# Attention units of one branch and two heads instead of one head and two branches

## The diff under test

A unit is now one branch of a pair of heads. Head r of the pair uses partitions 64r to 64r + 63 of queries and keys in its score product, 64 rows instead of 128. The value products take the two heads in turn for each block of keys; their outputs lie in PSUM partitions 0 to 63 and 64 to 127. The numbers of units, of products and of their columns stay as they are. VectorE and ScalarE work on two heads of one branch where they worked on two branches of one head, in blocks of the same size, and the gates are read accordingly. The layout of keys and its zeros stay as they are.

```diff
@@ -661,21 +661,23 @@
                     ins = pe.transpose(ps[:, 4 + t % 2, q * P:(q + 1) * P], pc[:, t, q * P:(q + 1) * P], ident)
                 ins.then_inc(sem("pc_tr"), 1)
 
-            units = [(t, h) for t in range(NT) for h in range(HEADS)]
+
+            units = [(t, pr, b) for t in range(NT) for pr in range(PAIRS) for b in range(2)]
 
             def scores(n):
 
-                t, h = units[n]
+                t, pr, b = units[n]
                 if n >= 2:
 
                     pe.wait_ge(sem("exp_done"), n - 1)
-                for b in range(2):
-                    ins = pe.matmul(ps[:, 2 * (n % 2) + b, 0:(t + 1) * P], qT[:, h // 2, t * P:(t + 1) * P],
-                                    ktz[:, b, h // 8, h % 2, 0:(t + 1) * P], start=True, stop=True)
+                for r in range(2):
+                    rows = slice(64 * r, 64 * r + 64)
+                    ins = pe.matmul(ps[:, 2 * (n % 2) + r, 0:(t + 1) * P], qT[rows, pr, t * P:(t + 1) * P],
+                                    ktz[rows, b, pr // 4, r, 0:(t + 1) * P], start=True, stop=True)
                 ins.then_inc(sem("scores"), 1)
 
             def prob_transposes(n):
-                t, h = units[n]
+                t = units[n][0]
 
                 pe.wait_ge(sem("prob_ready"), n + 1)
                 if n:
@@ -688,21 +690,19 @@
 
             def weighted_values(n):
 
-                t, h = units[n]
-                pr, r = n // 2, h % 2
+                t, pr, b = units[n]
                 bank = 6 + pr % 2
                 pe.wait_ge(sem("probT"), n + 1)
-                if r == 0:
-                    if pr >= 2:
-
-                        pe.wait_ge(sem("oT_ready"), pr - 1)
-                    quad, half = h // 4, (h // 2) % 2
-                    pe.matmul(ps[:, bank, 0:P], vcbd[:, h // 8, half * P:(half + 1) * P], pcT[:, t, quad, :],
+                if b == 0:
+                    if n >= 4:
+
+                        pe.wait_ge(sem("oT_ready"), n // 2 - 1)
+                    pe.matmul(ps[:, bank, 0:P], vcbd[:, pr // 4, (pr % 2) * P:(pr % 2 + 1) * P], pcT[:, t, pr // 2, :],
                               start=True, stop=False, skip_group_check=True)
-                for b in range(2):
-                    for j in range(t + 1):
-                        ins = pe.matmul(ps[r * 64:(r + 1) * 64, bank, 0:P], vals[:, j, b, (h // 8) * DH:(h // 8 + 1) * DH],
-                                        probT[:, n % 2, b, j * P:(j + 1) * P], start=False,
+                for j in range(t + 1):
+                    for r in range(2):
+                        ins = pe.matmul(ps[r * 64:(r + 1) * 64, bank, 0:P], vals[:, j, b, (pr // 4) * DH:(pr // 4 + 1) * DH],
+                                        probT[:, n % 2, r, j * P:(j + 1) * P], start=False,
                                         stop=(b == 1 and j == t), skip_group_check=True)
                 ins.then_inc(sem("pv"), 1)
 
@@ -1081,20 +1081,20 @@
                 act.activation(pcT[:, t, :, :], ps[:, 4 + t % 2, :].rearrange("p (q n) -> p q n", q=4), ACT.Copy)\
                    .then_inc(sem("pcT_ready"), 1)
 
-            units = [(t, h) for t in range(NT) for h in range(HEADS)]
+            units = [(t, pr, b) for t in range(NT) for pr in range(PAIRS) for b in range(2)]
 
             def attend():
                 for n in range(len(units) + 4):
                     if 3 <= n < len(units) + 3:
                         m = n - 3
-                        t, h = units[m]
+                        t = units[m][0]
                         act.wait_ge(sem("prob_tr"), m + 1)
                         if m >= 2:
                             act.wait_ge(sem("pv"), m - 1)
                         act.activation(probT[:, m % 2, :, 0:(t + 1) * P], ps[:, 4:6, 0:(t + 1) * P], ACT.Copy)\
                            .then_inc(sem("probT"), 1)
                     if n < len(units):
-                        t, h = units[n]
+                        t = units[n][0]
                         act.wait_ge(sem("neg_max"), n + 1)
                         if n >= 4:
 
@@ -1106,9 +1106,9 @@
                         ins.then_inc(sem("exp_done"), 1)
                     if n >= 4 and (n - 4) % 2:
                         m = n - 4
-                        t, h = units[m]
+                        t, pr, _ = units[m]
                         act.wait_ge(sem("pv"), m + 1)
-                        act.activation(hTk[:, h // 2, t * P:(t + 1) * P], ps[:, 6 + (m // 2) % 2, 0:P], ACT.Copy)\
+                        act.activation(hTk[:, pr, t * P:(t + 1) * P], ps[:, 6 + (m // 2) % 2, 0:P], ACT.Copy)\
                            .then_inc(sem("oT_ready"), 1)
 
             def moe(l):
@@ -1452,13 +1452,13 @@
                         dve.tensor_scalar(neg_max(u), raw_max(u), -SCALE, None, ALU.mult).then_inc(sem("neg_max"), 1)
                     if n:
                         m = n - 1
-                        t, h = units[m]
-                        gate = gates[:, t * 48 + 16:t * 48 + 48].rearrange("p (b h) -> p b h", b=2)[:, :, h]
+                        t, pr, b = units[m]
+                        gate = gates[:, t * 48 + 16 * (b + 1) + 2 * pr:t * 48 + 16 * (b + 1) + 2 * pr + 2]
                         dve.wait_ge(sem("exp_done"), m + 1)
                         link(dve.reciprocal(inv_l(m % 2), sum_l(m % 2)))
-                        for b in range(2):
-                            p_b = prob[m % 4][:, b, 0:(t + 1) * P]
-                            ins = dve.tensor_scalar(p_b, p_b, inv_l(m % 2)[:, b:b + 1], gate[:, b:b + 1], ALU.mult, ALU.mult)
+                        for r in range(2):
+                            p_r = prob[m % 4][:, r, 0:(t + 1) * P]
+                            ins = dve.tensor_scalar(p_r, p_r, inv_l(m % 2)[:, r:r + 1], gate[:, r:r + 1], ALU.mult, ALU.mult)
                         ins.then_inc(sem("prob_ready"), 1)
 
             def residual(l, t):
```

## The computation

```python
for each head h, group g = h // 8:
    ss  = q[h] @ ks[g].T * scale            # 512 x 512, causal
    o_s = softmax(ss) @ vs[g]
    sw  = q[h] @ kw[g].T * scale
    o_w = softmax(sw) @ vw[g]
    o[h] = gate_c * o_c + gate_s * o_s + gate_w * o_w
y = o @ w_out
```

## The kernel as it stood

| | |
|---|---|
| time, median of 3 runs | 2161.26 us (2156.8 to 2163.75) |
| the profiled execution's own time | 2151.02 us |
| its span | 2148.9 us |
| mean granted TensorE clock | 0.876 |
| TensorE busy | 1649.9 us (77%) |
| VectorE busy | 633.1 us (29%) |
| ScalarE busy | 350.7 us (16%) |
| mean DMA rate | 253 GB/s |
| score products, line 673 | 88.6 us busy |
| value products, line 704 | 83.7 us busy |

### Its profile

One profiled execution on the slowest core, in us unless ns is written; L12 is line 12 of the kernel. 1 busy time (PEld: TensorE's weight loads), 2 busy tenths in 40 slices (PEclk: granted clock), 3 DMA queues, 4 the chain that ended last, 5 costly groups with the idle time before them and its releaser, 6 DMA issues.

```text
span 2148.9 us, 18745 instructions
## 1 busy us (share of the span) xinstructions
PE 1649.9 (77%) x6611; PEld 817.2 (38%) x6611; DVE 633.1 (29%) x1295; ACT 350.7 (16%) x862; POOL 226.3 (11%) x301
## 2 busy tenths in 40 slices
PE   1898799998577776778674399998857877877872
PEld 0444677765223232323231145445523332333330
DVE  5775686632322222121211300013240010010102
ACT  1222465531000000000000111122100000000000
POOL 1100000001111111111100100010111111111100
PEclk9998699997699888889887689999769999998996
DMA  9632200002699999999996620020359999999985
GB/s 336 218 127 79 79 1 1 1 1 107 262 390 403 415 398 407 395 416 398 413 400 245 241 97 0 10 78 0 133 238 400 419 405 407 411 399 406 405 327 233
DMA packets 124067, 542.65 MB, mean 253 GB/s; under 512 B 20250, under 2 KB 57403, under 8 KB 72564
## 3 DMA queue, kind: packets, MB, share of 16 engines
q1 hardware_dynamic: 113300, 525.21, 61.5%
q0 software_dynamic: 10720, 16.82, 2.1%
HBM read 536.46 MB, written 23.86 MB: 261 GB/s over the span
## 4 chain that ended last, share of the span: by engine, by line
PE 55%; DMA 30%; DVE 6%; SPq 4%; issue 2%; ACT 1%; POOL 1%; POOLq 0%; DVEq 0%; ACTq 0%
DMA area<-in_moe_w_up 24%; PE ps L759 15%; PE ps L780 6%; PE ps L845 5%; PE ps L717 5%; PE ps L590 4%; PE ps L673 4%; PE ps L704 4%; PE ps L828 3%; DMA ada_bias<-in_ada_b 2%; PE ps L686 2%; SPq L318 1%; SPq L301 1%; DVE ada_acc L1283 1%; PE ps L578 1%
## 5 line engine op out<-in xcount | busy, mean ns | idle before, releaser
L759 PE MATMUL ps<-area,hT 128*64 128x512 f32 x2144 | 555.2, 677 | 171.8 <-DMA area<-in_moe_w_up 169.8
L759 PEld LDWEIGHTS ps<-area,hT 128*64 128x64 f32 x2144 | 188.9, 156 | 494.8 <-issue 487.3
L1606 DVE TENSOR_TENSOR hT<-hT,ps 128x256 f32<-128x256 f32 x67 | 28.2, 421 | 840.4 <-ACT hT L1130 840.4
L780 PE MATMUL ps<-area,hT 128*64 128x512 f32 x1072 | 245.7, 598 | 2.1 <-issue 1.6
L780 PEld LDWEIGHTS ps<-area,hT 128*64 128x64 f32 x1072 | 87.7, 138 | 145.6 <-issue 145.6
L1130 ACT ACTIVATE hT<-ps 128x256 f32<-128x256 f32 x67 | 25.7, 383 | 687.2 <-PE ps L759 687.2
L547 PE MATMUL ps<-ada_acc,ones 128*128 128x384 f32 x64 | 39.9, 717 | 109.1 <-DVE ada_acc L1283 109.1
L845 PE MATMUL ps<-area,hT 128*128 128x512 f32 x256 | 112.1, 600 | 0.0
L717 PE MATMUL ps<-area,hT 128*128 128x512 f32 x256 | 110.4, 593 | 1.2 <-ACT hT L1217 0.8
L484 POOL COPY row_cur<-slot_row 128x1 int32 (+1 forms) x67 | 13.0, 194 | 884.3 <-DVE hn L1615 884.3
L1283 DVE SCALAR_TENSOR_TENSOR ada_acc<-ada_buf,cond,ada_acc 128x384 f32<-128x384 f32 x168 | 104.0, 619 | 5.9
(11 more groups left out here) (261 smaller groups left out, 1608.6 us busy)
## 6 DMA issues: line engine op xcount, KB each, us to landing
area<-in_moe_w_gate SPq DMA_DIRECT2D x67, 2048.0 KB, 14.8
area<-in_moe_w_up SPq DMA_DIRECT2D x67, 2048.0 KB, 18.6
area<-in_moe_w_down SPq DMA_DIRECT2D x67, 2048.0 KB, 10.3
ada_buf<-in_ada_w SPq DMA_DIRECT2D x24, 1536.0 KB
arena<-in_ada_w SPq DMA_DIRECT2D x8, 1536.0 KB
area<-in_mlstm_w_in SPq DMA_DIRECT2D x3, 4096.0 KB, 14.8
area<-in_nsa_w_in SPq DMA_DIRECT2D x8, 920.0 KB, 14.4
area<-in_nsa_cmp_w SPq DMA_DIRECT2D x2, 2048.0 KB, 11.2
```

The source lines that it names most:

```text
L759: ins = pe.matmul(ps[64 * h:64 * h + 64, 0, :].rearrange("p (m n) -> p m n", m=2), xbT[u if x is None else x][:, k % 4, k // 4, :], w_gu(u ...
L780: ins = pe.matmul(ps[64 * half:64 * half + 64, 4, :], hidT[:, k % 2, k // 2, :], w_dn(u)[:, k, half * 512:(half + 1) * 512], start=(k == 0 ...
```

## On the chip

New time over old: 0.9752, so faster.

The changed kernel took 2109.88 us (median of 4 runs, 2100.43 to 2110.57) beside 2162.3 us for the kernel before: a ratio of 0.9752, 95% interval 0.9719 to 0.9785. In a second set of runs it took 2112.06 us beside 2155.99 us, ratio 0.9788 (0.9762 to 0.9813). It is faster by 44 to 52 us; the prediction was 2134 us, within 2120 to 2152.

The account below looks back on a forecast made before the run. TensorE was taken to set the pace where the change acts. Tile gains of 17, 12, 4 and 0 us made 33 us, lowered to 27, so 2134 us was predicted, between 2120 and 2152.

Parts of the forecast that it names:

- the discount for short passes: Whole attention stage: 33 us if everything overlaps, taken as 27 us because short passes may not pair fully.
- the last, third and second tile: Expected gains by token tile: last 17 us (16 units x 1.05), third 12 us (0.73 each), second 4 us.
- the first tile: First token tile: bound by VectorE and latency, so no gain expected.
- the score term: Last tile's four score passes, 1.91 us: three slots, 1.28 us, and turns make 1.66 in all, 0.25 us saved a unit.
- the new turn: Before the transposes of each unit: the array changes shape after row-half scores, costing 0.18 us.
- Values in turn: Last tile's 16 value passes, 1.89 us: alternating column halves takes 8.5 slots and the turn, 1.09 us, 0.80 saved.
- VectorE in the second tile: Second tile: 0.4 us a unit by the sum, cut to about 0.27, 4 us, as VectorE is busy 22.01 of 25 us.

## Looking back

### Why the prediction was wrong: the direction was right, the gain nearly twice as large

**The main cause.** The attention stage was bound by TensorE, and the change makes two halves of its array run at once: the two halves of the rows in the score products, the two halves of the columns in the value products. A unit of the last token tile went from 4.79 to 3.22 us, and the stage from 210.2 to 164.7 us; those 45.5 us stand beside the 44 to 52 us by which the kernel got faster. With both score products put into one row half, the four passes of a unit of the last tile were back at 1.91 us from 1.06, so in the scores it is the two halves and not the shorter contraction that gains. The 16 value passes of such a unit took 1.89 us in one column half, 1.51 with one head's eight before the other's, and 1.02 with the heads in turn. The forecast was 27 us for the stage. Of the 18 us that it was short, 6 are the discount for short passes, and about 10, 4 and 2 are the last, third and second tile; the first tile took back 3.5.

**The step that failed: scores.** For the score term I let a pass overlap only its direct neighbour. Each float32 product is two passes; of the order a, a, b, b, I reckoned that only the middle two meet, three slots of 0.43 us (a slot is the time of one pass), 1.28 us and a turn of 0.20. I wrote that I lower this term, as no row showed overlap by rows, but the sum has the 0.25 us a unit as it comes out. Measured are two slots, 1.06 us in all. Net of the new turn the scores of a last-tile unit gave 0.70 us and not 0.25, which is 7 us in the last tile alone. What was missed is how far a half may run ahead. With 128-row scores and the value products left in blocks, one head wholly before the other, the value passes of a unit took 0.59, 1.07 and 1.51 us in the second, third and last tile, where they took 1.02, 1.45 and 1.89: always about four passes of 0.107 us less. The starts of the records agree: in all three tiles the second head's series of passes begins with the fourth from the end of the first head's, at 402.225 beside 402.219 us in the last tile. So up to about four passes at the end of one half's run go beside the first of the other half. The two passes of a score product are within that reach. That kernel took 2140.22 us beside 2155.84 without one product next to one of the other half except at the change of heads, a gain for which the prediction had no term.

The Trainium skill, "TensorE: Matmul & The Clock Gate", section "The mechanism", says that products start and end strictly in program order, without reordering. By that rule a run of eight in one half and then eight in the other could overlap only by one pass, an estimated 15 slots, 1.61 us and the turn. The trace differs: the passes took 1.51 us with the turn in it, and the second half's first pass started 0.32 us before the eighth of the first half (402.225 and 402.547 us). The measurement decides.

**Values in turn.** For the 16 value passes of a unit of the last tile, the heads in turn, I expected 8.5 slots and a turn, 1.09 us; measured 1.02. The step was right but for half a slot, and the fear that short passes of 128 columns pair less well than the 512-column ones of the expert stage was unfounded: 16 passes and their turn fit in 1.02 us, 8 x 0.107 and 0.16. Cutting the sum for all tiles from 33 to 27 us for it went the wrong way.

**The new turn.** I expected 0.18 us between row-half scores and transposes; the eight transposes went from 0.87 to 1.02 us, 0.15 us. With scores over all rows they stayed at 0.87. The Trainium skill, "TensorEngine Tiling (Array Packing)", section "Key Properties", says that a change of tiling mode drains the engine. The trace agrees in that the turn costs time, 0.15 us.

**VectorE in the second tile.** I held the gain of the second tile down to 4 us because VectorE was busy for 22 of 25 us there. It came to 5.7 us. VectorE is now busy for 19.02 of 20 us there, and its chain of 2.11 us a unit makes 33.8 of the tile's 33.9 us: that limit was right. The third tile gave 16.5 us for the 12 expected, the last 26.6 for 17; there TensorE sets the pace, but for the first 9 us or so of the third.

**The clock, which the prediction left out.** I expected nothing in the first tile. It got 3.5 us longer, 31.9 for 28.4, as the granted clock stayed at 1.2 GHz until between 280 and 288 us, in the kernel before until between 256 and 264. TensorE was busy in the changed kernel for 7.57 of the 8 us from 256 us on and for all of each following window until the clock rose. With the first tile's scores alone over full rows the clock rose at the early time again, the first tile took 29.2 us and the kernel 2100.87 us beside 2112.06; the stage has 3.4 us of these 11.2. The change is thus faster in spite of what it does to the clock.

**What stays open.** Outside the stage nothing was changed, yet medians and stage don't agree to better than some 8 us: 52 us in the first set for 45.5 of the stage, 44 in the second for 45.3, and the kernel with the first tile's scores over full rows gains 11 where its stage gains 3.4. In single traces the last expert stage alone varies between 555.6 and 567.2 us from one kernel to the next, with the same work; the shortest is that of the kernel just named, 7.5 us below the changed kernel's beside it. Whether a part of it follows from the granted clock behind the attention stage was not tried.

### What to carry to other kernels

Where TensorE sets the pace and a product fills only 64 rows or 64 columns, give its partner the other half and put the two near each other: here four passes of distance were still bridged, so a run of two float32 products in each half already overlaps in full. Drop zero padding that only picks rows, but count a turn of the array, 0.15 to 0.2 us, for each change of form, and look at the granted clock where the stage begins: in a short tile that ran at 1.2 GHz at first, the full-row form was the faster one (29.2 against 31.9 us). Then look which engine comes next; here VectorE was within 10% of TensorE after the change.

### What was not expected of the hardware

- Passes of one half started beside up to about four passes of the other half that stand ahead of them: eight and eight passes in blocks took 1.51 us where sixteen in one half took 1.89.
- A float32 product over 64 rows took as long as one over 128 (1.91 us for four passes of 512 columns); only two row halves at once saved time (1.06 us).
- With row-half scores the granted clock went from 1.2 to 2.4 GHz some 24 us later, although TensorE was busy for 8.00 of 8 us in each of the three windows from 264 us on.
